# Halo attention moved into the attend stage of an eight-core attention and convolution kernel

## The chip, the cores and the metric

The kernel runs on the 8 cores of one Trainium2 chip. Each core runs the same program on two of the sixteen blocks of 128 tokens; the cores exchange nothing. The metric is the device time in microseconds of the slowest core.

## What is computed

A trunk of two layers over 2048 tokens with 16 meta tokens ahead of them (T = 2064 keys), width 1024. Layer 0 is latent attention with 16 heads and a gate, layer 1 a gated causal convolution of width 3. Cut to what matters:

```python
proj = h @ w_in                                   # c_q 384, c_kv 256, k_rope 32, z 1024
q = rms_norm(c_q) @ w_uq                          # 16 heads of 64 + 32 (roped)
c_kv = rms_norm(c_kv)
k_nope, v = c_kv @ w_uk, c_kv @ w_uv              # 16 heads of 64 each
s = (q_nope . k_nope + q_rope . k_rope) * scale   # masked where the key's chunk is later
o = softmax(s) @ v
h1 = layer_norm(alpha * h + (o * silu(z)) @ w_o)
b, c, u, z = split(h1 @ conv_w_in)                # the convolution looks 2 tokens back
h2 = layer_norm(alpha * h1 + (b * conv3(c * u) * silu(z)) @ conv_w_out)
```

Because the convolution looks two tokens back, a core needs layer 0 also for the two tokens ahead of each of its two blocks. These are the halo: 4 tokens, with 16 heads 64 rows (`HROWS`). Columns of a core's own tokens number 2 x 130 = 260 (`OC`).

## The kernel before

All arithmetic is in fp32. Almost every product is made of three matmuls on rounded parts (`split_matmul`: hi x hi, hi x lo, lo x hi), so each operand is first split: a copy rounds it to `hi` and a subtraction leaves `lo`. The program is a row of stages, each a block of its own, in which all engines meet at the end; `program` calls them in order.

**Project** (to about 115 us) makes latents, the compressed queries and the gates silu(z). The latents `lat_d` and the gates `zs_d` are also written to DRAM.

**Attend** (about 115 to 410 us) goes over heads. For each head there are 8 chunks of scores in three units (A's early keys, B's early keys, and both blocks' later keys as one unit for A). Each engine follows a fixed string (`TENSOR_ORDER`, `SCALAR_ORDER`, `VECTOR_ORDER`), one letter an item; the n-th appearance of a letter is item n. TensorE: `q`, `k`, `v` make queries, keys and values of a head, pair or group of heads from latents; `S` makes a chunk of scores into one of the 4 banks of `b_ring`; `T` transposes its exponentials into one of the 3 banks of `b_pool`; `V` weighs values with them into `b_o_ps`. ScalarE: `E` exponentials, `H` and `U` the hi parts of transposed weights and of projections, `O` half of an output copied. VectorE: `M` maxima, `L` and `U` the lo parts, `R` the rotation of a query, `O` outputs added into `own.o` and, for the third unit, folded (line 1000, both inputs in SBUF). Banks of `b_pool` go round over T, q, k and v items in TensorE's order, and an item waits until the item three before it has been taken (`pool_free`). Heads are not normalised here: `own.o` holds three units (A early, B early, A late) with their maxima in `nmax` and their sums in `csum`. GpSimd splits the weights of q, k and v, adds the rotated halves of queries and, behind the last query, prepares `w_uk` (`uk_hi`, `uk_lo`) for `halo_queries`, by which TensorE turns the 64 halo queries into latent space just before the last V items.

**Halo** (`stage_halo`, about 410 to 447 us) is attention of the 64 halo rows in latent space: scores against the latents (256) and the roped keys in 5 parts, a mask added by one more matmul a part, one softmax over all keys, its transposes, the sum over the latents (loaded back from DRAM and split), and the product with `w_uv`. Meanwhile the unit weights of all heads are made by VectorE, transposed, written to DRAM and read back over all partitions (`wide`); three multiplications bring `own.o` to its softmax, and gates are multiplied in. Between its parts TensorE runs 53 matmuls whose output nobody reads (`keep_clock`, line 66). At the end SyncE loads the first three tiles of `w_mix`.

**Mix** (about 447 us to the end) multiplies the gated output by `w_o`, normalises, and runs the convolution layer.

## Time and profile before

| | us |
|---|---|
| runs of the kernel: median of 3 | 624.42 (623.72 to 624.83) |
| the profiled execution | 623.36 |
| its span on the slowest core (core 5) | 621.8 |
| spans of all cores | 616.4 to 621.8 |
| TensorE busy in the span | 578.6 (93%) |
| VectorE busy | 464.4 (75%) |
| ScalarE busy | 390.6 (63%) |
| GpSimd busy | 157.1 (25%) |

The profile shows one execution on its slowest core. Times in a row are microseconds from the first instruction. Matmuls are pipelined: the duration in a row (0.28 us for 256 columns) contains the time in which the next one has already begun, so the price of a matmul is the distance between two starts. PE is TensorE's matmul, PEld its weight load, DVE is VectorE, ACT is ScalarE, POOL is GpSimd. L numbers are lines of the kernel.

### The profile page before, as it was taken

The numbers are of one execution on the slowest core, as the hardware profiler recorded it, in microseconds if no ns is written. First come the engines' busy times: TensorE is split into PE (matmuls) and PEld (weight loads), VectorE is DVE, ScalarE is ACT, GpSimd is POOL, SyncE is SP. The second block draws the span as 40 slices with busy tenths as digits, with TensorE's granted clock in tenths as the row PEclk, the third lists the DMA queues.
The fourth block names the chain that finished last, engine by engine and source line by source line (L and its number), as shares of the span: only waits on it lengthen the run. The fifth ranks groups of instructions, "written<-read, shape, count | busy, mean of one in ns | idle before, by whom it ended". The sixth has DMA issues, their size and how long they took to land. (4 is left out here: it accounts for less than half of the span.)

```text
span 621.8 us, 13854 instructions; the slowest of 8 cores (616.4 to 621.8 us)
## 1 busy us (share of the span) xinstructions
PE 578.6 (93%) x4209; PEld 544.6 (88%) x4209; DVE 464.4 (75%) x852; ACT 390.6 (63%) x888; POOL 157.1 (25%) x153
## 2 busy tenths in 40 slices
PE   6899988699999999999999999889899799999992
PEld 5899988699999999999999999757698799999991
DVE  3766677458988988799978999933778685666765
ACT  4477655447877888688877898654445554444434
POOL 5225180454022123112132121503315300000042
PEclk9999998999999999999999999979999899999996
DMA  8666754301000010001000001048495066556502
GB/s 192 198 200 191 226 144 132 83 23 31 23 14 23 27 27 15 1 23 31 23 14 23 15 2 66 3 129 238 147 294 166 27 176 197 177 184 187 169 2 67
DMA packets 23239, 60.77 MB, mean 98 GB/s; under 512 B 3116, under 2 KB 11100, under 8 KB 22236
## 3 DMA queue, kind: packets, MB, share of 16 engines
q1 hardware_dynamic: 22736, 59.29, 32.3%
q10 hardware_dynamic: 432, 0.59, 0.4%
q8 instruction: 37, 0.61, 0.4%
q14 instruction: 34, 0.28, 0.2%
HBM read 55.51 MB, written 4.37 MB: 96 GB/s over the span
## 5 line engine op out<-in xcount | busy, mean ns | idle before, releaser
L804 ACT ACTIVATE room<-b_ring,neg_max 128x384 f32<-128x384 f32 (+2 forms) x128 | 74.5, 584 | 11.4 <-DVE neg_max L965 10.0
L58 PE MATMUL m_banks<-m_h_hi,m_w_hi 128*128 128x260 f32 x256 | 73.1, 285 | 3.2 <-DVE m_h_lo L1578 2.7
L60 PE MATMUL m_banks<-m_h_hi,m_w_lo 128*128 128x260 f32 x256 | 73.0, 285 | 0.0
L59 PE MATMUL m_banks<-m_h_lo,m_w_hi 128*128 128x260 f32 x256 | 72.9, 285 | 0.0
L962 DVE TENSOR_REDUCE b_cmax<-b_ring 128x1 f32<-128x384 f32 (+2 forms) x128 | 68.8, 553 | 2.2 <-PE b_ring L60 1.3
L910 PE MATMUL b_pool<-identity,room 128*128 128x128 f32 (+1 forms) x416 | 63.2, 273 | 2.4 <-DVE b_pt_lo L987 1.7
L747 POOL TENSOR_TENSOR spare<-spare,b_q_sines 32x260 f32<-32x260 f32 x16 | 11.8, 736 | 181.8 <-DVE spare L975 181.8
L910 PEld LDWEIGHTS b_pool<-identity,room 128*128 128x128 f32 (+1 forms) x416 | 48.2, 136 | 10.0 <-issue 5.5
L423 DVE TENSOR_TENSOR p_tile_lo<-room,p_tile_hi 128x1024 fp32r<-128x1024 f32 (+2 forms) x30 | 37.3, 1247 | 25.7 <-ACT p_tile_hi L284 24.9
L987 DVE TENSOR_TENSOR b_pt_lo<-b_pool,b_pt_hi 128x384 fp32r<-128x384 f32 x96 | 51.5, 552 | 5.2 <-ACT b_pt_hi L815 4.5
L815 ACT ACTIVATE b_pt_hi<-b_pool 128x384 fp32r<-128x384 f32 x96 | 45.3, 491 | 13.0 <-PE b_pool L910 12.3
L58 PEld LDWEIGHTS m_banks<-m_h_hi,m_w_hi 128*128 128x128 f32 x256 | 48.8, 190 | 3.7 <-issue 3.7
L284 ACT ACTIVATE p_tile_hi<-room 128x1024 fp32r<-128x1024 f32 (+2 forms) x30 | 29.1, 976 | 32.7 <-PE p_banks L60 31.0
L58 PE MATMUL b_ring<-k_hi,b_q_hi 128*128 128x384 f32 (+2 forms) x128 | 48.4, 378 | 0.7 <-DVE b_q_lo L982 0.5
L60 PEld LDWEIGHTS m_banks<-m_h_hi,m_w_lo 128*128 128x128 f32 x256 | 48.9, 191 | 0.0
L59 PEld LDWEIGHTS m_banks<-m_h_lo,m_w_hi 128*128 128x128 f32 x256 | 48.9, 191 | 0.0
L982 DVE TENSOR_TENSOR k_lo<-b_pool,k_hi 64x416 fp32r<-64x416 f32 (+1 forms) x80 | 46.7, 583 | 2.6 <-ACT k_hi L832 1.0
L832 ACT ACTIVATE k_hi<-b_pool 64x416 fp32r<-64x416 f32 (+1 forms) x80 | 40.8, 510 | 10.5 <-PE b_pool L60 8.3
L1414 ACT ACTIVATE m_w_hi<-room 128x1024 fp32r<-128x1024 f32 x29 | 30.4, 1056 | 26.9 <-PE m_banks L60 26.9
L58 PE MATMUL p_banks<-p_wkv_hi,p_tile_hi 128*128 128x288 f32 (+1 forms) x136 | 41.3, 304 | 6.4 <-DVE p_wkv_lo L428 3.2
L1561 DVE TENSOR_TENSOR m_w_lo<-room,m_w_hi 128x1024 fp32r<-128x1024 f32 x29 | 36.2, 1251 | 13.8 <-ACT m_w_hi L1414 13.8
L58 PE MATMUL b_pool<-b_wv_hi,lat_hi 128*128 128x256 f32 (+1 forms) x136 | 39.8, 292 | 4.1 <-POOL b_wv_lo L762 3.9
(314 smaller groups left out, 1892.3 us busy)
## 6 DMA issues: line engine op xcount, KB each, us to landing
room<-w_mix SPq DMA_DIRECT2D x30, 512.0 KB, 4.6
m_raw<-w_mix SPq DMA_DIRECT2D x18, 512.0 KB, 4.7
room<-x_keys SPq DMA_DIRECT2D x14, 512.0 KB, 4.8
room<-w_own SPq DMA_DIRECT2D x11, 512.0 KB, 4.4
spare<-w_uq SPq DMA_DIRECT2D x16, 192.0 KB, 2.5
latents<-p_kv SPq DMA_DIRECT2D x3, 512.0 KB, 6.6
room<-unit_weights SPq DMA_DIRECT2D x2, 768.0 KB, 8.5
spare<-w_kv SPq DMA_DIRECT2D x4, 288.0 KB, 6.9
```

Source lines behind the costliest of these rows:

```text
L58: nc.tensor.matmul(out, w_hi, x_hi, start=start, stop=False)
L59: nc.tensor.matmul(out, w_hi, x_lo, start=False, stop=False)
L60: return nc.tensor.matmul(out, w_lo, x_hi, start=False, stop=stop)
L423: nc.vector.tensor_tensor(t_lo[:, i % SPLIT1, cols], raw[:, i % RAW1, cols], t_hi[:, i % SPLIT1, cols].bitcast(F32), ALU.subtract).then_in ...
L804: nc.scalar.activation(p[:, at:at + w], ring[:, n % RING, 0:w], ACT.Exp, bias=own.nmax[:, u, h:h + 1], accum_out=own.csum[:, u, h, x:x + 1 ...
L815: nc.scalar.activation(to, of, ACT.Copy).then_inc(pt_hi_done, 1)
L832: nc.scalar.activation(to, of, ACT.Copy).then_inc(up_hi, 1)
L910: last = nc.tensor.transpose(bank[0:keys, c * P:c * P + P], p[:, at + c0:at + c0 + keys], ident[:, :])
L962: nc.vector.tensor_reduce(cmax[:, unit % 2, x:x + 1], ring[:, n % RING, 0:w], AX, ALU.max).then_inc(m_step, 1)
L982: nc.vector.tensor_tensor(to, of, hi.bitcast(F32), ALU.subtract).then_inc(up_split, 1)
L987: nc.vector.tensor_tensor(to, of, hi.bitcast(F32), ALU.subtract).then_inc(pt_split, 1)
L1561: nc.vector.tensor_tensor(w_lo[:, w % SPLIT4], raw[w % RAW4], w_hi[:, w % SPLIT4].bitcast(F32), ALU.subtract).then_inc(w_split, 1)
```

## The change

`stage_halo` is gone. Its work becomes items of the attend stage, with letters of their own in the three orders and in a fourth string for GpSimd (`POOL_TAIL`); all three orders are new from their first letter on. Queries have 4 slots (`QSLOTS`) in place of 2, so that they can be made earlier.

- TensorE's new items: `h` the halo's latent queries (as before, at another place and into a bank of `b_pool`), `a` their transposes, `x` the scores in 5 parts, `y` the transposes of the exponentials, `z` the sum over latents in 3 parts, `o` transposes of the result, `u` the product with `w_uv`, `w` the unit weights of a pair of heads. All of them take a bank of `b_pool`.
- The mask is no matmul of its own any more: four spare rows of the keys hold the halo's mask, and the same rows of the halo queries the marks (`halo_marks`).
- `z` multiplies hi and lo weights side by side (128 stationary columns) with a hi latent, and the hi weights with the lo latent: 2 matmuls a block in place of 3; VectorE adds the two halves (`add_ol`).
- `u` gives the result already transposed: 48 matmuls with 8 moving columns each, in place of 12 with 512 columns, two copies and 8 transposes.
- The unit weights are made in three batches of heads (0 to 11, 12 and 13, 14 and 15); ScalarE repeats those of a pair over 64 columns, three fp32 matmuls with the identity spread them over partitions (`widen`), and VectorE multiplies the pair's outputs from PSUM (`normalise`). The way through DRAM is gone.
- GpSimd splits the latents in 6 parts and folds and gates 7 of the 8 pairs (`gate`); the fold of line 1000 stays where it was.
- `w_mix`'s first three tiles and the split `w_uv` have places of their own, so the first tile can be loaded during attend, the other two once `w_uv` is split. `keep_clock` remains only in mix.

```diff
...
 KCH = 416
 KPARTS = -(-T // KCH)
+QSLOTS = 4
+HALO_PARTS = [[1, 2, 3, 4], [5, 6, 7, 8], [9, 10, 11, 12], [13, 14, 15, 16], [0]]
+L_PARTS = [[1, 2, 3], [4, 5, 6], [7, 8, 9], [10, 11, 12], [13, 14, 15], [16, 0]]
...
 TENSOR_ORDER = (
...
-    "TSkkSVTkSVTSTSkSkqSTVVSSTSTVVTSTSTSVTSTTSVVTSTTSSVVTVTSTTVVTTTVVVTVV"
...
+    "vqTSSTVTVTSTSkSkqVVTVTSTkSTTVSVSTSkTVVSVTSkSVSTvVSvSTqSTTSvSTTSVkSvqSTSTkkVkSkvSTVSTTqVVSTSTSvSTVwTTVVwTSSVVTSwvTSvSvSTS"
+    "TSwhTwTVaSTkxTVTTVkSxwSVTkkxTSSkTVxSxSTTVSTySVVySTTSzTSTVVSTySTVTSTVTVyzSTTVSVyTTVVTVTzwVoVwu"
 )
 SCALAR_ORDER = (
...
-    "HHHEEHOEHHHEOHHEHOHO"
...
+    "EHHyeEEyOHHEeeHEHEOHEyHvHHwHEOyEEeHHEOHyEHEbvOHHowpO"
...
 VECTOR_ORDER = (
...
-    "LMULMMLLLMOMLLLOMMLMLMLLOMLLLOLLLOLO"
...
+    "MOUURLOMLLUMUMLMLOLMUMLOLMMUMLOUMMULRMLMLUUMMLLMUURMLMULUUMbUUULOMMLLRcLOULULMMwMLMOLwMLLMwMUMLUULMMMLwOLwLMaMLULmLbMLUO"
+    "wcLmMUULMMmULOmmMMLMLMLyyOLMMLzMLLMOLMyLMLLvOLyzMLLMOLbyLicOLzLwvpOwgf"
+)
+POOL_TAIL = (
+    "GGGLLGLLLLGGGG"
 )
...
+            def gates(m):
+                if m >= 2:
+                    sp.wait_ge(gated, m - 1)
+                sp.dma_start(zs[:, m % 2], own.zs_d[:, m]).then_inc(zs_in[m % 2], 16)
+
+            def latents(n):
+                b0, b1 = L_PARTS[n][0], L_PARTS[n][-1]
+                if n == 0:
+                    sp.wait_ge(ql_made, 1)
+                if n >= 2:
...
+            gates(1)
+            latents(0)
+            latents(1)
+            for n in range(2, len(L_PARTS)):
+                if n == 4:
+                    sp.wait_ge(h_scores, len(HALO_PARTS))
+                    sp.wait_ge(up_made, len(UPS))
+                    sp.dma_start(uv_raw, ins["w_uv_all"]).then_inc(uv_in, 16)
+                    sp.dma_start(own.mix_raw[:, 0:KD * P], ins["w_mix"][0]).then_inc(own.mix_in[0], 16)
+                gates(n)
+                latents(n)
+            gates(PAIRS - 2)
+            gates(PAIRS - 1)
+            sp.wait_ge(uv_split, 2)
+            for i in range(1, EARLY4):
+                sp.dma_start(own.mix_raw[:, i * KD * P:(i + 1) * KD * P], ins["w_mix"][i]).then_inc(own.mix_in[i], 16)
 
         @block.gpsimd
...
+            def split_latents(n):
+                pool.wait_ge(l_in[n % 2], 16 * loads_till(n))
+                if n == 0:
+                    pool.wait_ge(up_made, len(UPS))
+                if n >= 2:
+                    pool.wait_ge(ol_made, (n - 2) // 2 + 1)
+                for hi, lo, of in l_cells(n):
+                    round_hi(nc, hi, l_raw(n)[:, of], zero[:, 0:1]).then_inc(l_hi_done, 1)
+                pool.wait_ge(l_hi_done, parts_split(n + 1))
+                for hi, lo, of in l_cells(n):
+                    nc.gpsimd.tensor_tensor(lo, l_raw(n)[:, of], hi.bitcast(F32), ALU.subtract).then_inc(l_split, 1)
...
+            def gate(i):
+                last = i == PAIRS - 1
+                if not last:
+                    pool.wait_ge(weighted, i + 1)
+                    nc.gpsimd.tensor_tensor(own.o[:, i, 0:P], own.o[:, i, 0:P], own.o[:, i, 2 * P:3 * P], ALU.add).then_inc(folded, 1)
...
+                pool.wait_ge(own.halo_gates, i + 1)
+                nc.gpsimd.tensor_tensor(two_blocks(own.o[:, i, 0:2 * P]), two_blocks(own.o[:, i, 0:2 * P]), zs[:, i % 2].rearrange("p (a t) -> p a t", t=SEG)[:, :, HALO:], ALU.mult).then_inc(gated, 1)
+
+            queries()
+            key_weights()
+            for letter, n in numbered(POOL_TAIL):
+                {"L": split_latents, "G": gate}[letter](n)
 
...
+            def repeat_weights(i):
+                act.wait_ge(joined, [2 * i < of.stop for of in BATCHES].index(True) + 1)
+                if i:
+                    act.wait_ge(widened, i)
+                else:
+                    act.wait_ge(up_made, UP_AT["q", HEADS - 1, 0] + 1)
+                nc.scalar.activation(own.wide[:, :].rearrange("p (u h c) -> p u h c", u=UNITS, h=2),
+                                     w_[:, :, 2 * i:2 * i + 2].rearrange("p u (h c) -> p u h c", c=1).to_broadcast([P, UNITS, 2, 64]), ACT.Copy).then_inc(repeated, 1)
...
+            def score_halo(n):
+                k0, keys = in_part[n]
...
+                out = pool_bank(("x", n))[0:HROWS, 0:keys]
+                for k in range(KKV):
+                    split_matmul(nc, out, ql_parts[0][:, k], ql_parts[1][:, k], own.lat_hi[:, k, k0:k0 + keys], own.lat_lo[:, k, k0:k0 + keys], k == 0, False)
+                roped = own.k_hi[NOPE:P, 0, k0:k0 + keys], own.k_lo[NOPE:P, 0, k0:k0 + keys]
+                split_matmul(nc, out, *qr_parts, *roped, False, True).then_inc(h_scores, 1)
...
+            def weigh_halo(n):
+                bank_free(("z", n))
+                bank = pool_bank(("z", n))
+                blocks = [(m, j, b) for m in (2 * n, 2 * n + 1) for j, b in enumerate(L_PARTS[m])]
+                pe.wait_ge(l_split, parts_split(2 * n + 2))
...
+                for m, j, b in blocks:
+                    rows = key_cols(b)[1]
+                    hi, lo = l_pair(m, j)
+                    both = pt_pair(b, rows)
+                    first, final = b == blocks[0][2], b == blocks[-1][2]
+                    if not first:
+                        nc.tensor.matmul(bank[0:HROWS, 0:KVL], both[:, 0:HROWS], lo[0:rows], start=False, stop=False)
+                    last = nc.tensor.matmul(bank[:, 0:KVL], both, hi[0:rows], start=first, stop=final)
+                    if first:
...
+            def halo_values(_):
+                pe.wait_ge(ol_split, KKV)
...
+                for i in range(PAIRS):
+                    cols = slice(i * 2 * HR, (i + 1) * 2 * HR)
+                    for k in range(KKV):
+                        of = slice(i * P, i * P + P)
+                        last = split_matmul(nc, pool_bank(("u", 0))[:, cols], own.uv_hi[:, k, of], own.uv_lo[:, k, of], ql_parts[0][:, k, cols], ql_parts[1][:, k, cols], k == 0, k == KKV - 1)
...
+            def widen(i):
+                pe.wait_ge(repeated, i + 1)
+                bank_free(("w", i))
+                for u in range(UNITS):
+                    last = nc.tensor.matmul(pool_bank(("w", i))[:, u * P:(u + 1) * P], own.wide[:, u * P:(u + 1) * P], ident[:, :], start=True, stop=True)
+                last.then_inc(widened, 1)
+
...
-def stage_halo(nc, own, ins):
...
+            def units_apart(n):
+                of = BATCHES[n]
+                n0, n2 = own.nmax[:, 0, of], own.nmax[:, 2, of]
+                dve.wait_ge(m_done, UNITS * of.stop)
+                then(nc.vector.tensor_tensor(e_[:, 2, of], n0, n2, ALU.min))
+                nc.vector.tensor_tensor(e_[:, 0, of], e_[:, 2, of], n0, ALU.subtract).then_inc(apart, 1)
+                nc.vector.tensor_tensor(e_[:, 1, of], e_[:, 2, of], n2, ALU.subtract).then_inc(apart, 1)
+
+            def unit_weights(n):
+                of = BATCHES[n]
+                dve.wait_ge(exps, PER_HEAD * of.stop)
+                then(nc.vector.reduce_sum(sums[:, :, of], own.csum[:, :, of, :], axis=AX))
+                dve.wait_ge(weights_exp, n + 1)
+                then(nc.vector.tensor_tensor(sums[:, 0, of], sums[:, 0, of], e_[:, 0, of], ALU.mult))
+                then(nc.vector.tensor_tensor(sums[:, 2, of], sums[:, 2, of], e_[:, 1, of], ALU.mult))
+                then(nc.vector.tensor_tensor(sums[:, 0, of], sums[:, 0, of], sums[:, 2, of], ALU.add))
+                then(nc.vector.reciprocal(sums[:, 0:2, of], sums[:, 0:2, of]))
+                then(nc.vector.tensor_tensor(w_[:, 0, of], e_[:, 0, of], sums[:, 0, of], ALU.mult))
+                then(nc.vector.tensor_tensor(w_[:, 2, of], e_[:, 1, of], sums[:, 0, of], ALU.mult))
+                nc.vector.tensor_copy(w_[:, 1, of], sums[:, 1, of]).then_inc(joined, 1)
...
+            def normalise(i):
+                dve.wait_ge(widened, i + 1)
+                dve.wait_ge(o_read, 4 * i + 4)
+                dve.wait_ge(o_folded, 2 * i + 2)
+                nc.vector.tensor_tensor(own.o[:, i, :], own.o[:, i, :], pool_bank(("w", i))[:, 0:UNITS * P], ALU.mult).then_inc(weighted, 1)
+
+            def gate_last(_):
+                i = PAIRS - 1
+                dve.wait_ge(weighted, i + 1)
+                then(nc.vector.tensor_tensor(own.o[:, i, 0:P], own.o[:, i, 0:P], own.o[:, i, 2 * P:3 * P], ALU.add))
+                dve.wait_ge(zs_in[i % 2], 16 * (i // 2 + 1))
+                nc.vector.tensor_tensor(two_blocks(own.o[:, i, 0:2 * P]), two_blocks(own.o[:, i, 0:2 * P]), zs[:, i % 2].rearrange("p (a t) -> p a t", t=SEG)[:, :, HALO:], ALU.mult)
...
+            def halo_out(_):
+                outputs = pool_bank(("u", 0))[:, 0:PAIRS * 2 * HR].rearrange("p (i c) -> p i c", c=2 * HR)
+                dve.wait_ge(halo_made, 1)
+                dve.wait_ge(own.halo_gates, PAIRS)
+                dve.wait_ge(gated, PAIRS - 1)
+                for e, rows in ((0, slice(0, 64)), (1, slice(64, P))):
+                    nc.vector.tensor_tensor(own.o[rows, :, 2 * P:2 * P + HR], outputs[rows, :, e * HR:(e + 1) * HR], zh[rows, :, :], ALU.mult).then_inc(dve_step, 1)
+                    steps[0] += 1
+                dve.wait_ge(dve_step, steps[0])
...
         stage_mix(nc, own, ins, out)
...
```

## Rows read from the trace of the kernel before

**Rows 1.** Busy time by engine in four stretches; columns: stretch, its length, engines, granted clock.
```profile
170.00:210.00 40.00, 39.80 (x292) 38.17 (x292) 33.95 (x79) 30.29 (x87) 8.85 (x10) 1.00 0.05 15
370.00:390.00 20.00, 19.70 (x139) 18.14 (x138) 18.67 (x42) 17.03 (x49) 2.94 (x8) 1.00 0.15 54
390.00:400.00 10.00, 8.35 (x58) 6.98 (x56) 9.57 (x16) 6.49 (x19) 8.09 (x2) 1.00 0.00 0
...
410.00:447.00 37.00, 33.77 (x198) 24.15 (x198) 20.44 (x39) 17.12 (x32) 10.40 (x3) 0.91 0.66 196
```

**Rows 2.** The longest wait of TensorE from 130 to 400 us: us in total, times, longest.
```profile
PE b_pool L910 <- DVE b_pt_lo L987: 1.5, 2, 1.3
```

**Rows 3.** Timeline of TensorE where attend ends, halo runs and mix begins.
```profile
407.16 1.12 PE L929 MATMUL b_o_ps<-b_late,b_v 128*128 128x256 f32 x8
410.04 0.31 PE L1144 MATMUL h_banks<-identity,halo_latent_queries 64*128 64x64 f32 x2 [1.77 <-PEq L635]
...
447.57 3.20 PE L66 MATMUL m_banks<-o,identity 128*128 128x256 f32 x8 [1.46 <-PEq L1016]
```

**Rows 4.** Timeline of VectorE: last of attend, a chained pair, last of halo.
```profile
409.43 0.29 DVE L1000 TENSOR_TENSOR o<-spare 64x128 f32<-64x128 f32 x1
...
412.91 0.18 DVE L1228 TENSOR_TENSOR h_sums<-h_sums,h_e 128x16 f32<-128x16 f32 x1 [0.17 <-DVE h_sums L1226]
413.19 0.17 DVE L1229 TENSOR_TENSOR h_sums<-h_sums,h_e 128x16 f32<-128x16 f32 x1
...
446.62 0.55 DVE L1277 TENSOR_TENSOR o<-h_banks,h_zs 64x16 f32<-64x16 f32 x4
```

**Rows 5.** Timeline of TensorE, start to start: transposes, 512 columns, 256 columns, transposes of 64.
```profile
396.66 0.52 PE L910 MATMUL b_pool<-identity,room 128*128 128x128 f32 x3 [0.17 <-DVE b_late L987]
396.94 0.48 PE L58 MATMUL b_ring<-k_hi,b_q_hi 128*128 128x512 f32 x1
...
423.69 0.39 PE L60 MATMUL h_banks<-lat_hi,h_ql_lo 128*64 128x512 f32 x1
423.92 0.39 PE L58 MATMUL h_banks<-lat_hi,h_ql_hi 128*64 128x512 f32 x1
...
434.20 0.28 PE L58 MATMUL h_banks<-h_l_hi,h_pt_hi 128*64 128x256 f32 x1
434.32 0.28 PE L59 MATMUL h_banks<-h_l_lo,h_pt_hi 128*64 128x256 f32 x1
...
444.87 0.46 PE L1204 MATMUL h_banks<-identity,h_l_raw 64*128 64x64 f32 x4
445.26 0.85 PE L66 MATMUL h_banks<-lat_hi 128*128 128x256 f32 x5
```

**Rows 6.** The same in the mix stage: fp32 matmuls with the means, four instructions for two.
```profile
478.22 1.04 PE L1497 MATMUL m_banks<-m_sq,m_means 128*128 128x260 f32 x4
479.09 0.60 PE L1520 MATMUL m_banks<-m_y,m_means 128*128 128x260 f32 x2
```

**Rows 7.** Timeline of GpSimd: a rounding of 2048 columns, one split of 512.
```profile
120.23 1.04 POOL L76 TENSOR_TENSOR b_wv_hi<-spare,zero 128x512 fp32r<-128x512 f32 x1 [1.62 <-DMA spare<-w_uv]
121.42 1.27 POOL L762 TENSOR_TENSOR b_wv_lo<-spare,b_wv_hi 128x512 fp32r<-128x512 f32 x1
...
389.87 3.60 POOL L76 TENSOR_TENSOR b_v<-spare,zero 128x2048 fp32r<-128x2048 f32 x1 [7.05 <-DMA spare<-w_uk_t]
```

**Rows 8.** Timeline of VectorE: the folding of an odd head's output, twice.
```profile
390.57 3.05 DVE L1000 TENSOR_TENSOR o<-spare 64x128 f32<-64x128 f32 x1
...
401.50 0.28 DVE L1000 TENSOR_TENSOR o<-spare 64x128 f32<-64x128 f32 x1
```

**Rows 9.** VectorE by line, shapes apart, 130 to 400 us; columns: count, busy us, mean ns, idle before.
```profile
L987 DVE TENSOR_TENSOR b_pt_lo<-b_pool,b_pt_hi 128x384 fp32r<-128x384 f32 x93 | 50.0, 552 | 5.2 <-ACT b_pt_hi L815 4.5
...
L982 DVE TENSOR_TENSOR b_q_lo<-spare,b_q_hi 96x260 fp32r<-96x260 f32 x15 | 8.1, 540 | 0.3 <-ACT b_q_hi L832 0.3
L1000 DVE TENSOR_TENSOR o<-spare 64x128 f32<-64x128 f32 x14 | 7.1, 507 | 1.5
```

More of the change, by code:

```diff
@@ L651, in stage_attend @@
         cmax, zero = sb("b_cmax", [P, 2, PARTS]), own.zero
+        zs, zh = sb("b_zs", [P, 2, OC]), sb("b_zs_halo", [P, PAIRS, HR])
+        tops, part_sums, row = sb("b_tops", [HROWS, len(HALO_PARTS)]), sb("b_part_sums", [HROWS, len(HALO_PARTS)]), sb("b_row", [HROWS, 3])
+        neg_max, row_sum, inv_sum = (row[:, n:n + 1] for n in range(3))
+        sums, e_, w_ = sb("b_sums", [P, UNITS, HEADS]), sb("b_e", [P, 3, HEADS]), sb("b_w", [P, UNITS, HEADS])
+        uv_raw = own.mix_raw[:, KD * P:KD * P + KKV * D]
         ring = ctx.enter_context(nc.psum_tensor("b_ring", [P, RING, 512], F32))
@@ new lines, in turn_halo @@
+            def turn_halo(n):
+                pe.wait_ge(h_exps, n + 1)
+                bank_free(("y", n))
+                for j, b in enumerate(HALO_PARTS[n]):
+                    k0, rows = key_cols(b)
+                    last = nc.tensor.transpose(pool_bank(("y", n))[0:rows, j * HROWS:(j + 1) * HROWS], s[:, k0:k0 + rows], ident[0:HROWS, 0:HROWS])
+                last.then_inc(h_turned, 1)
+            def weigh_halo(n):
[3 more added lines that the diff above has]
+                pe.wait_ge(l_split, parts_split(2 * n + 2))
+                pe.wait_ge(h_split, max(m for m, part in enumerate(HALO_PARTS) if any(b in part for _, _, b in blocks)) + 1)
+                for m, j, b in blocks:
[7 more added lines that the diff above has]
+                    if first:
+                        nc.tensor.matmul(bank[0:HROWS, 0:KVL], both[:, 0:HROWS], lo[0:rows], start=False, stop=False)
+                last.then_inc(ol_made, 1)
@@ L1249, in _ @@
-            late_l(0)
-            for n in range(parts):
-                for j, (of, rows, blocks) in enumerate(turned_views(n)):
-                    dve.wait_ge(pt_hi_done, views_done(n))
-                    nc.vector.tensor_tensor(pt_lo[rows, blocks], of, pt_hi[rows, blocks].bitcast(F32), ALU.subtract).then_inc(pt_split, 1)
-                if n == 1:
-                    late_l(1)
-            dve.wait_ge(exped, parts)
-            then(nc.vector.reduce_sum(row_sum, part_sums[:, :], axis=AX))
@@ L1286 @@
+            for letter, n in VECTOR_STEPS:
+                {"M": top, "R": rotate, "U": project_lo, "L": turned_lo, "O": output, "a": ql_low, "m": halo_top, "y": halo_lo, "b": units_apart, "c": unit_weights,
+                 "w": normalise, "g": gate_last, "z": add_ol, "i": halo_sums, "p": ol_low, "v": uv_low, "f": halo_out}[letter](n)
 LAYERS = 2
```

497 lines of the change are left out of this document (209 added, 288 removed).

## The prediction

> **What bounds the kernel now.** I read the busy time by stretch first, then the waits of TensorE, then the timelines of two engines around the halo stage. In the middle of attend TensorE is busy in 39.80 of 40.00 us at the full granted clock, and VectorE in 33.95 [rows 1]; the longest wait of TensorE over 270 us is 1.5 us in total [rows 2]. So attend is bound by TensorE's work: what is put into it costs its own price there, unless another engine becomes late. VectorE is the one to watch: 18.67 of 20 us from 370 us on and 9.57 of 10 after that, where TensorE has only 8.35 [rows 1]. The halo stage is bound by its chain of dependences: GpSimd, VectorE and ScalarE are each far from full, and a part of TensorE's 33.77 us is filler of `keep_clock`, at a mean granted clock of 0.91 [rows 1].
>
> **What is removed.** The last product of attend begins at 407.16 and ends at 408.28 [rows 3]; VectorE's last fold of attend ends at 409.72, and its last gating of the halo stage at 447.17 [rows 4]. The difference, 37.45 us, is what goes: the stage, one meeting of all engines, its table load, the way of the unit weights through DRAM. Nothing else ran in that time, so all of it is on the path. The fixed start of mix stays, with its 1.46 us of idle TensorE [rows 3].
>
> **What is added to TensorE**, by distances between starts. 512 columns cost 0.23 us, 256 columns 0.12, four transposes of 64 columns 0.39, so 0.10 each [rows 5]. An fp32 matmul of 260 columns costs 0.87 / 2 = 0.43 [rows 6], so one of 128 columns an estimated 0.21.
> - `x`: 4 parts of 9 matmuls with 512 columns, 8.3; the part of the meta keys has 9 with 16 columns, at most 0.10 each, 0.6 taken. 8.9.
> - `y`: 17 transposes, 1.7. `a` and `o`: 4 more, 0.4.
> - `z`: 34 matmuls of 256 columns, 4.1.
> - `u`: 48 matmuls with 8 moving columns and 128 stationary ones. The trace has none of that form. From below, three transposes with a 128-column load take 0.28, so 0.09 each; from above, 0.12 with 256 columns [rows 5]. Between 4.3 and 5.8; I take 5.0, nearer the transposes, because here too the load is the larger part.
> - `w`: 24 fp32 matmuls of 128 columns, 5.1; from above, if part of the price is fixed, 0.28 each, 6.7; from below 0.17, 4.1.
> - Change of kind: the first matmul behind transposes costs 0.32 where the next of its group costs 0.23 [rows 5], so 0.08 for each of the 25 new items, 1.7 with those that have it already in their price left out.
>
> Together 26.9 us. `h` costs the same in its new place. The bounds of `u`, `w`, of the small part and of the changes of kind give 23.5 to 29.5.
>
> **The tail.** Before, 1.44 us lie between the last product and the last fold (408.28 to 409.72). After, `w7` and `u` follow the last V, and while they run (5.7 us) output, fold, `normalise` (0.55, as a VectorE operation of 384 columns [rows 9]) and `gate_last` are done. Behind `u` come only the two small multiplications of `halo_out`, like those at 446.62 [rows 4], some 0.5 us. Gain 0.9.
>
> **Work that is hidden, and its cover.** ScalarE gets about 17 us (five copies and five exponentials of scores, five hi parts, eight repeats, `w_uv`'s hi part), about 0.5 us each by VectorE's comparable rows, in a stretch where it was busy in 17.03 of 20 us before new TensorE time is added [rows 1]; it stays below TensorE. VectorE gets about 26 us: eight `normalise` 4.4, the three batches of unit weights with some 11 chained steps at 0.28 [rows 4] 9.2, maxima 3, the `ol` additions 2.5, the lo parts of `w_uv` 2.4, the rest 4.5. GpSimd splits 4352 columns of latents at (1.04 + 1.27) / 512 [rows 7], 19.6 us, and folds and gates about 10. It waited most of the time before (8.85 us busy of 40 [rows 1]), so its own time is covered; but L4 and L5 can begin only when `z1` has freed their cells, and take about 6.5 us, while TensorE has about 7.5 us of other work between `z1` and `z2`. The cover is thin there. SyncE's queue: the DMAs of latents, gates, `w_uv` and tile 0 of `w_mix` are in line; each later load of latents waits for a split, and those of gates queue behind. At 15 to 54 GB/s the DMA is nearly idle in this stretch [rows 1], so size is no matter. Tiles 1 and 2 of `w_mix` wait for the second `uv_low`, close to the end, but are not used until some 5 us into mix; I cost them at nothing. If the cover fails, ScalarE waits for them at the start of mix, at most 4 us.
>
> **The port that VectorE shares.** The fold on line 1000, alone, takes 0.28 us; at 390.57 it took 3.05 and ended at 393.62 [rows 8]. A GpSimd rounding ran from 389.87 to 393.47 [rows 7]. So a VectorE operation with two inputs in SBUF waits for the end of GpSimd's. Over 14 folds of attend the mean is 0.507 [rows 9], so 0.22 us lost on each. The Trainium skill, SBUF — State Buffer, "Who interferes with whom", states it as a rule: a VectorE instruction with two SBUF inputs contends with a GpSimd instruction that reads SBUF, and the later fully blocks. The trace agrees, 0.28 against 3.05 us; by the page alone each such step could cost a whole GpSimd instruction. The change sends about 33 such steps (five per batch of unit weights and three before it, folds, `uv_low`, `gate_last`) into a stretch where GpSimd is busy about half of the time with operations of about 1.3 us: an expected 0.35 us each, 12 us for VectorE. Its slack: the last 97 us of attend become 124, VectorE's 82 to 90 us (85 to 93%) become 108 to 116. So 8 to 16 us are free, and most of it is absorbed. Not absorbed is the last batch `c2`: it waits for the last exponential, stands in front of `z2`, the last L, `v1` and `p`, and so of `u`, and in its time GpSimd runs L5 and the gates. I take 2.5 us for all late steps at the end, from 0 to 8.
>
> **Sum.** -37.45 + 26.9 - 0.9 + 2.5 = -8.95. From 623.36 of the profiled execution to 614.4; that execution lies 1.06 below the median of the runs, so 615.5 against 624.42. The other parts of attend have new orders too, but with 0.2 us idle in 40 there is nothing to win in them, and I expect the same fill.
>
> **Rivals.**
> - *No stall at all, and cheap short matmuls.* For it: the old last stretch leaves TensorE 1.65 us idle in 10 [rows 1], which new items could fill. Against: VectorE is nearly full there. -37.45 + 23.5 - 0.9 = -14.9, so 609.6. Chance 0.15.
> - *The softmax's chain stalls TensorE in its queue.* The old stage had to fill its waits: 53 fillers of 256 columns at 0.12 are 6.4 us, and TensorE was idle in 3.2 of its 37.0 us [rows 1]. In the new order TensorE passes `y0` about 3.1 us behind `x4`, and copy, maximum, exponential of 512 columns and their signals need about 2.7. If those waits return in `a` to `x0`, `x4` to `y0`, `z2` to `o` and `o` to `u`, they cost 9.6 in place of 2.5: 622.6. Everything behind the waiting item stops with it, S and T of the heads too. For it: an engine's order is fixed, so an error in one wait isn't made good. Against: between most steps lie 2 to 5 us of other items. Chance 0.18.
> - *VectorE becomes the bound* (slower). Place: from the first batch of unit weights to the end. Price: 33 steps with a mean block b, less the slack of 12. It decides once 33b - 12 is over the 11.4 us that the rest of the sum gains, so b above 0.71. At 0.9 it gives 624.42 - 11.4 + 17.7 = 630.7. For it: 3.05 us once, and GpSimd's operations follow one another closely. Against: the mean was 0.22 at a GpSimd share of 22%. Chance 0.09.
> - *Nearly all is given back* by both of these in part: 623 to 625. Chance 0.03.
>
> **Numbers.** The forecast has 0.55 and gives 615.5, its own range 612 to 619. The range for 8 in 10 goes from 609.5, the first rival, to 622.5, the second. A measurement of this kernel can't tell less than 0.2% from no change. Faster 0.88, same 0.03, slower 0.09.
>
> **What would show it.** Attend ends near 438 us (mix's first TensorE row near 438.5 against 447.57), with TensorE's idle in its last 60 us below 5 us. `u` takes 4.3 to 5.8 us, an fp32 matmul of `w` near 0.21. Waits of TensorE for `b_e`, `b_w` or `halo_latent_queries` of VectorE, or two-input steps of 1 us and more in rows where GpSimd runs, show the port. TensorE waiting above 1 us at `y0`, `z2` or `o` shows the chain. The prediction is wrong if attend's middle loses its fill under the new orders, or if mix begins at a lower clock or waits for tiles 1 and 2.

## The result, and the profile after

The changed kernel took 633.13 us (median of 8 runs, 631.67 to 650.03) beside 624.31 us for the kernel before (8 runs, 623.47 to 624.87): ratio 1.0142, interval 1.0127 to 1.0157. Slower, where 615.5 and faster were predicted. The profiled execution took 632.65 us. The ratios leave runs out in which a die was disturbed; where the granted clock itself is the question, I count every run.

First the page of the changed kernel: its busy line, and the granted clock in 40 slices.

```profile
span 631.0 us, 14052 instructions; the slowest of 8 cores (613.4 to 631.0 us)
...
PE 592.0 (94%) x4207; PEld 562.1 (89%) x4207; DVE 468.3 (74%) x882; ACT 387.1 (61%) x894; POOL 179.2 (28%) x192
...
PEclk8999998899999999999999999997787888888887
```

The cores spread over 17.6 us, and the clock stands at 8 tenths to the end of mix. So I looked at two cores by stretch: core 5, which was also the slowest of before, and core 7, the slowest of after. Columns as in [rows 1].

```profile
core 5 of [0, 1, 2, 3, 4, 5, 6, 7], span 618.4 us
...
370.00:390.00 20.00, 20.00 (x118) 15.43 (x117) 15.40 (x38) 12.99 (x32) 0.89 (x2) 1.00 0.15 47
...
410.00:420.00 10.00, 9.01 (x69) 8.07 (x67) 9.71 (x19) 7.64 (x21) 5.42 (x5) 1.00 0.28 81
420.00:430.00 10.00, 7.23 (x53) 6.19 (x52) 8.31 (x25) 5.72 (x15) 5.64 (x10) 1.00 0.10 28
430.00:440.00 10.00, 9.81 (x48) 9.57 (x47) 4.16 (x10) 1.39 (x5) 2.43 (x4) 0.52 0.30 107
...
500.00:540.00 40.00, 40.00 (x336) 40.00 (x335) 27.34 (x40) 18.85 (x26) 0.00 (x0) 1.00 0.66 194
```

```profile
core 7 of [0, 1, 2, 3, 4, 5, 6, 7], span 631.0 us
...
440.00:450.00 10.00, 8.95 (x39) 8.10 (x40) 5.40 (x12) 6.71 (x12) 0.34 (x2) 0.57 0.41 127
450.00:460.00 10.00, 10.00 (x77) 10.00 (x77) 6.15 (x8) 3.19 (x3) 2.33 (x2) 0.83 1.00 321
500.00:540.00 40.00, 40.00 (x302) 40.00 (x302) 24.29 (x36) 17.90 (x24) 0.00 (x0) 0.81 0.61 177
```

Attend is as full as forecast, then two things happen. On every core the clock stands at its half level (0.50, 1.2 GHz) for some time between 428 and 449 us. On cores 0, 1, 6 and 7 it then rises to 1.00 for 3 to 4 us and drops to 0.81 for the rest of mix: 302 matmuls in 40 us where core 5 does 336. These four cores have a mean clock of 0.92 to 0.93 over the whole kernel, the others 0.97. In the timed runs two to eight cores showed the lower mean, in all 8 runs (I call such cores low below); a mean does not tell where the clock was lost.

The tail of attend (from the last V to mix), TensorE of core 5; it answers to [rows 3]:

```profile
428.77 0.91 PE L1189 MATMUL b_pool<-identity,unit_weights_wide 128*128 128x128 f32 x6 [1.55 <-DVE b_late L1233]
429.43 0.72 PE L1108 MATMUL b_o_ps<-b_late,b_v 128*128 128x256 f32 x4
430.34 0.37 PE L1171 MATMUL b_pool<-identity,halo_latent_queries 64*128 64x64 f32 x2 [0.19 <-DVE b_late L1233]
430.64 1.22 PE L1108 MATMUL b_o_ps<-b_late,b_v 128*128 128x256 f32 x4
431.66 1.48 PE L1189 MATMUL b_pool<-identity,unit_weights_wide 128*128 128x128 f32 x6
432.80 0.35 PE L58 MATMUL b_pool<-b_v,uv_hi 128*128 128x8 f32 x1
433.01 0.35 PE L59 MATMUL b_pool<-b_v,uv_hi 128*128 128x8 f32 x1
...
442.82 0.35 PE L60 MATMUL b_pool<-b_v,uv_lo 128*128 128x8 f32 x1
444.23 3.58 PE L66 MATMUL m_banks<-o,identity 128*128 128x256 f32 x8 [1.05 <-PEq L642]
447.54 0.39 PE L58 MATMUL m_banks<-m_g_hi,m_w_hi 128*128 128x260 f32 x1
```

The row at 407.16 in [rows 3] holds the last two V items, four matmuls each, 0.12 us apart, so the last V began near 407.6. Now it starts at 430.64, 23.0 us later. But `u` starts its 48 products 0.21 us apart and needs 10.2 us, so mix begins only 3.3 us earlier (444.23 against 447.57). The longest of what TensorE waited for between 330 and 447 us on this core (total, times, longest):

```profile
PE b_pool L1089 <- DVE b_pt_lo L1233: 1.9, 2, 1.0
PE b_pool L1189 <- DVE b_late L1233: 1.6, 1, 1.6
PE m_banks L66 <- PEq L642: 1.1, 1, 1.1
PE b_pool L1089 <- DVE b_v L1271: 0.5, 1, 0.5
```

The waits for `b_pt_lo` and `b_late` are waits for VectorE, but none is of the size that the rivals gave. And VectorE, in the last batch of unit weights and behind `u`:

```profile
422.38 0.90 DVE L1277 TENSOR_TENSOR b_e<-neg_max 128x2 f32<-128x2 f32 x1
...
425.51 0.58 DVE L1288 TENSOR_TENSOR b_sums<-b_sums 128x2 f32<-128x2 f32 x1
...
434.54 0.43 DVE L1305 TENSOR_TENSOR o<-o,b_zs 128x256 f32<-128x256 f32 x1 [0.17 <-DVE o L1303]
443.42 0.41 DVE L1339 TENSOR_TENSOR o<-b_pool,b_zs_halo 64x32 f32<-64x32 f32 x2 [8.46 <-PE b_pool L60]
```

VectorE stands idle for 8.46 us because it has nothing left but the outputs of `u`: the tail is `u` alone.

### The profile page after: what moved, and what is told of

It reads as the page before. It is cut to its first block and busy times, and to the rows that moved or that the text cites. A ratio compares the mean times of both kernels' runs of the same rounds, so it can differ in the third digit from the quotient of the medians.

```text
span 631.0 us, 14052 instructions; the slowest of 8 cores (613.4 to 631.0 us)
## 1 busy us (share of the span) xinstructions
PE 592.0 (94%) x4207; PEld 562.1 (89%) x4207; DVE 468.3 (74%) x882; ACT 387.1 (61%) x894; POOL 179.2 (28%) x192
## 5 line engine op out<-in xcount | busy, mean ns | idle before, releaser
L58 PE MATMUL m_banks<-m_h_hi,m_w_hi 128*128 128x260 f32 x256 | 78.3, 306 | 2.7 <-DVE m_h_lo L1640 2.4
L59 PE MATMUL m_banks<-m_h_lo,m_w_hi 128*128 128x260 f32 x256 | 78.0, 305 | 0.0
L60 PE MATMUL m_banks<-m_h_hi,m_w_lo 128*128 128x260 f32 x256 | 77.9, 304 | 0.0
L58 PEld LDWEIGHTS m_banks<-m_h_hi,m_w_hi 128*128 128x128 f32 x256 | 56.1, 219 | 3.1 <-issue 3.1
L59 PEld LDWEIGHTS m_banks<-m_h_lo,m_w_hi 128*128 128x128 f32 x256 | 56.1, 219 | 0.0
L60 PEld LDWEIGHTS m_banks<-m_h_hi,m_w_lo 128*128 128x128 f32 x256 | 56.0, 219 | 0.0
L1476 ACT ACTIVATE m_w_hi<-first_mix_raw 128x1024 fp32r<-128x1024 f32 x29 | 30.4, 1055 | 32.8 <-PE m_banks L60 32.8
L1623 DVE TENSOR_TENSOR m_w_lo<-first_mix_raw,m_w_hi 128x1024 fp32r<-128x1024 f32 x29 | 35.7, 1234 | 16.6 <-ACT m_w_hi L1476 16.6
L60 PE MATMUL b_ring<-k_hi,b_q_lo 128*128 128x384 f32 (+2 forms) x128 | 43.4, 339 | 0.0
```

The costliest lines, as they stand in the source:

```text
L58: nc.tensor.matmul(out, w_hi, x_hi, start=start, stop=False)
L59: nc.tensor.matmul(out, w_hi, x_lo, start=False, stop=False)
L60: return nc.tensor.matmul(out, w_lo, x_hi, start=False, stop=stop)
L1623: nc.vector.tensor_tensor(w_lo[:, w % SPLIT4], raw[w % RAW4], w_hi[:, w % SPLIT4].bitcast(F32), ALU.subtract).then_inc(w_split, 1)
```

## The experiments

Below, "the record" is the first measurement, of the section above. The experiments ran in five groups, each timed together with the kernel before on one chip: e1 to e4 on a first, e5 to e8 on a second, e9 to e12 on a third, e13 to e16 on a fourth, e17 and e18 on the first again. On which chip the first measurement ran is not known.

My theory, *step*: the waits before the last items and the sparse form of `u` let the clock fall to half; mix's dense products then start from half clock, and that brings 0.81 into mix. The rival, *rest*: the chip had its rest in the old halo stage, and without one mix is held at 0.81.

**e1_warm_tail.** Fillers through the tail.

```
WARM = {("w", 6): 10, ("V", 78): 3, ("o", 0): 3, ("u", 0): 6}   # keep_clock ahead of these items
...
if i < PAIRS - 1:
    warm(4)          # behind each pair of u
...
warm(6)              # behind the last item
```

> The changed kernel with fillers (matmuls of 256 columns whose output nobody reads) at the end of attend: 10 ahead of w6, 3 ahead of V78, 3 ahead of o0, 6 ahead of u0, 4 behind each pair of u, 6 behind u. Nothing else changes. Theory step (the lower clock of 0.81 in mix is granted because TensorE comes from half clock straight into mix's dense products on all cores at once): the granted clock of the last stretch of attend stays near 1.00, mix runs at 1.00 on every core, u takes about 9 us with its fillers, and the kernel takes 612 to 618 us. Theory rest (0.81 is granted because 300 us of dense work are no longer followed by a lighter stage): mix stays at 0.81 on half or more of the cores and the time at 630 or above.

619.63 us (4 runs), ratio 0.9924, 0.9897 to 0.9951, 1.6 us over the range given: 56 fillers at 0.12 are up to 6.7 us. The clock is 1.00 on all cores from 400 us through mix, and no run has a low core.

**e2_rest_before_mix.** A rest of TensorE behind `halo_out`.

```
dve.wait_ge(dve_step, steps[0])
for _ in range(34):
    then(nc.vector.tensor_tensor(own.uv_lo[:, 0], own.uv_hi[:, 0].bitcast(F32), own.uv_hi[:, 0].bitcast(F32), ALU.subtract))
```

> The changed kernel with 34 chained VectorE subtractions of 1024 columns (about 1.3 us each, some 43 us) behind the last step of attend, so that TensorE rests ahead of mix. Theory step: mix still begins from half clock, so 0.81 stays on half or more of the cores: about 632 + 43 = 675 us. Theory rest: mix runs at 1.00 on all cores, about 617 + 43 = 660 us.

678.89 us (6 runs); six to eight cores were low in every run (the rest itself lowers every mean, to 0.94 on an undisturbed core), and the profile has about 0.8 in mix on cores 0 to 5 and 1.00 on 6 and 7. Core 1 by stretch:

```profile
core 1 of [0, 1, 2, 3, 4, 5, 6, 7], span 675.6 us
...
440.00:480.00 40.00, 1.93 (x10) 1.84 (x9) 34.77 (x31) 0.00 (x0) 0.00 (x0) 0.50 0.00 0
...
500.00:540.00 40.00, 37.68 (x254) 36.56 (x254) 29.19 (x42) 19.45 (x37) 16.46 (x15) 0.79 0.41 125
```

41 us of rest do not bring 1.00. *Rest* has fallen.

**e3_before_no_fillers.** The kernel before with every `keep_clock(nc, *idle, n)` of its halo stage set to 0, 53 fillers.

> The kernel before with its 53 fillers of the halo stage taken out. Theory step: the halo stage falls to half clock and mix begins from it, so mix gets 0.81 on some or all cores and the time rises by 10 us or more, to 635 or above. Theory rest: mix stays at 1.00, and the time is 624 to 630 (a halo stage partly at half clock).

Two kinds of run: 624.62 to 625.67 in four, 634.23 to 640.71 in eight, in which one or two pairs of cores are low (means of 0.90 to 0.94 where the rest have 0.97); over all 12 the median is 635.73. The profiled one is of the first kind, so where the eight lost their clock was not seen. But it speaks against *step*: on all eight cores the eight fillers with which mix begins take 3.40 to 3.75 us, where they take 1.97 at full clock (e4), and behind them mix has 1.00. Core 5:

```profile
450.00:455.00 5.00, 5.00 (x19) 4.30 (x18) 3.89 (x9) 4.99 (x12) 0.00 (x0) 0.50 0.69 224
```

The kernel before had shown it too, on cores 3 and 5: on core 5 the same eight took 3.20 us [rows 3], and mix then ran at 1.00. These falls cost little by themselves, as the profiled run took 624.88 us.

**e4_row_product.** `u` in another form: latents stationary, `w_uv` moving, as in the old stage. 12 matmuls of 512 columns, two copies, eight transposes, 13 fillers.

```
-for i in range(PAIRS):                      # 48 products of 8 columns
+for n in range(2):
+    cols = slice(n * (D // 2), (n + 1) * (D // 2))
     for k in range(KKV):
-        ... own.uv_hi[:, k, of], own.uv_lo[:, k, of], ql_parts[0][:, k, cols], ql_parts[1][:, k, cols] ...
+        ... ql_parts[0][:, k], ql_parts[1][:, k], own.uv_hi[:, k, cols], own.uv_lo[:, k, cols] ...
+    last.then_inc(rows_made, 1)
+keep_clock(..., 5)
+for i in range(PAIRS):
+    pe.wait_ge(rows_copied, i // (PAIRS // 2) + 1)
+    last = nc.tensor.transpose(ring_23[:, i * HROWS:(i + 1) * HROWS], s[:, i * P:i * P + P], ident[0:HROWS, 0:HROWS])
+last.then_inc(halo_made, 1)
+keep_clock(..., 8)
```

> The changed kernel with the product with w_uv as before the change: 12 matmuls of 512 columns, two copies by ScalarE, 8 transposes, 5 and 8 fillers between and behind, in place of 48 matmuls with 8 moving columns. The stretch from the start of the product to VectorE's last two multiplications falls from 10 us to about 6. Theory step: if the clock stays above half ahead of mix, mix runs at 1.00 and the kernel takes 610 to 616 us; w6 to w7 may still lose the clock, and then 0.81 stays. Theory rest: 0.81 stays, at 626 or above.

616.58 us (4 runs), ratio 0.9884, 0.9859 to 0.9910, no core low. The clock falls on cores 1 and 7 for a few us between 425 and 435 us and is 1.00 on all cores from 435 us through mix. TensorE of core 5:

```profile
430.21 0.74 PE L1113 MATMUL b_o_ps<-b_late,b_v 128*128 128x256 f32 x4
430.78 0.83 PE L1199 MATMUL b_pool<-identity,unit_weights_wide 128*128 128x128 f32 x6
432.17 0.41 PE L58 MATMUL b_ring<-uv_hi,b_v 128*64 128x512 f32 x1 [0.56 <-DVE b_v L1337]
...
435.65 0.96 PE L1191 MATMUL b_ring<-identity,spare 64*128 64x64 f32 x8
436.54 1.23 PE L66 MATMUL b_ring<-k_hi 128*128 128x256 f32 x8
438.07 0.45 PE L66 MATMUL m_banks<-o,identity 128*128 128x256 f32 x1 [0.30 <-PEq L642]
```

From last V to mix it is 7.9 us instead of 13.6.

The next four, on the second chip, were to confirm *step*, and one of them did not.

**e5_row_warm.** e4 and `{("w", 6): 10, ("V", 78): 3, ("o", 0): 3}` fillers ahead of these items.

> The row product of e4_row_product, and besides 16 fillers of 256 columns: 10 ahead of w6, 3 ahead of V78, 3 ahead of o. Nothing of the computation is left out. In e4 two cores showed 0.83 at 425 to 435 us and the first products of w_uv went 0.42 to 0.6 us apart in place of 0.23, some 1.2 us on the core concerned; the fillers stand in waits that are there anyway. If they keep the clock at 1.00: 615.4 to 616.6 us, at most 1.2 us below e4. If they cost their own time (16 at 0.12) instead: 617.5 to 618.5. If a core ever starts mix from half clock, mix shows 0.81 and the time is over 628.

616.30 us (4 runs, 616.07 to 616.42), ratio 0.9865, 0.9851 to 0.9880; clock 1.00 on all cores from 400 to 470 us. The 16 fillers cost nothing; a gain over e4 can't be told either.

**e6_row_rest.** e4 with the rest of e2 cut to `range(10)`.

> e4_row_product and 10 chained subtractions of VectorE (of 1.2 us each as in e2_rest_before_mix) between the last gating and mix: TensorE rests some 12 us and nothing else is changed, no product of 8 columns is in it. Nothing of the computation is left out. Theory step (half clock as dense work begins is what brings 0.81 into mix): half clock at mix's first matmuls, then 0.81 on some pairs of cores for the whole of mix: 616.6 + 12 + 12 to 15, so 640 to 644. Rival, the form of u (48 products of 8 columns leave the chip in a state that lasts; the rest and the half clock are harmless): 1.00 in mix, 616.6 + 12 + 2 for the first matmuls at half clock, so 629 to 631.

628.66 us (5 runs, one of them 648.92 with a die at a lower clock). TensorE of core 5:

```profile
450.41 3.75 PE L66 MATMUL m_banks<-o,identity 128*128 128x256 f32 x8 [13.19 <-PEq L642]
453.72 0.66 PE L58 MATMUL m_banks<-m_g_hi,m_w_hi 128*128 128x260 f32 x1
454.18 0.42 PE L59 MATMUL m_banks<-m_g_lo,m_w_hi 128*128 128x260 f32 x1
...
455.98 0.28 PE L59 MATMUL m_banks<-m_g_lo,m_w_hi 128*128 128x260 f32 x1
```

Mix starts at half clock, its dense products 0.21 us apart, and from 456 us on this core has 1.00, from 460 us all cores. So a start from half clock does not by itself bring 0.81: *step*, as I had put it, fails here too, as in e3.

**e7_row_rest_ramp.** e6 with 48 fillers in the second half of the rest.

> The same rest, but from its middle TensorE runs 48 fillers of 256 columns, so that mix starts with the clock back at 1.00. Nothing of the computation is left out. If what matters is the clock at which the dense products of mix begin: the fillers start at 0.50, end at 1.00, mix shows 1.00: 616.6 + 12 and up to 4 us for fillers that outlast the rest, so 628 to 633. If any rise from half clock on all cores brings 0.81, fillers too: 0.81 in the fillers' end and in the whole of mix, 640 to 647.

Inconclusive: 631.23 and 631.49 us with 1.00 in mix, and 641.30, 661.74 and 668.55 with two to four cores low; of these three there is no profile.

**e8_row_no_fillers.** e4 without its 13 fillers.

> e4_row_product without its 13 fillers (5 ahead of the eight transposes, 8 behind them). Nothing of the computation is left out. The 12 matmuls of 512 columns take some 2.8 us of TensorE at full clock. If it is this denser work alone that keeps the clock: 1.00 at mix's start, 615 to 616.5. If the fillers do it: half clock at mix's start on some cores and 0.81 behind it, 628 to 632, or some runs of each kind as in e3_before_no_fillers.

616.92 us (10 runs), ratio 0.9881, 0.9868 to 0.9894; one run, 625.82, with cores 2 and 3 at 0.93. The denser product alone does not hold the clock: in the profile all eight cores fall for a few us between 425 and 445 us, and three begin mix from there. Core 0, where 1.97 us would be full clock:

```profile
438.43 3.65 PE L66 MATMUL m_banks<-o,identity 128*128 128x256 f32 x8 [1.05 <-PEq L642]
```

It hardly costs time, because the dense product is short, and mix has 1.00 on all cores behind it.

e2 and e6 differ in the form of `u` and in the length of the rest, but also in the chip. The next four were for that, on the third chip.

**e9_after_again.** The changed kernel, not edited.

> The changed kernel, unchanged, beside the next three on one chip: e2_rest_before_mix (u and a rest of 41 us) showed 0.81 in mix, e6_row_rest (row product and a rest of 12 us) did not in 4 of 5 runs, but these ran on two chips. Nothing of the computation is left out. If the form of u or what u does to the clock brings 0.81: again about 633 us with 0.81 in mix in nearly every run. If the first chip did it: 619 to 621, like the undisturbed cores of its first profile (613 to 619 spans).

620.59 us (9 runs, 619.07 to 623.24), ratio 0.9939, 0.9923 to 0.9956. No core low in any run. Core 5, whose half clock in the tail is the same as on the record (0.52 and 0.62 there):

```profile
core 5 of [0, 1, 2, 3, 4, 5, 6, 7], span 619.0 us
...
430.00:440.00 10.00, 9.81 (x50) 9.51 (x49) 4.73 (x11) 1.82 (x5) 2.42 (x4) 0.55 0.32 107
440.00:450.00 10.00, 8.95 (x38) 7.80 (x39) 3.70 (x10) 5.15 (x11) 0.34 (x2) 0.59 0.28 96
...
500.00:540.00 40.00, 40.00 (x336) 40.00 (x335) 26.92 (x38) 19.07 (x28) 0.00 (x0) 1.00 0.64 194
```

On core 7 of the same execution `u` begins at full clock, ten products in 1.11 us:

```profile
434.19 0.25 PE L58 MATMUL b_pool<-b_v,uv_hi 128*128 128x8 f32 x1
...
435.30 0.25 PE L59 MATMUL b_pool<-b_v,uv_hi 128*128 128x8 f32 x1
...
437.35 0.35 PE L59 MATMUL b_pool<-b_v,uv_hi 128*128 128x8 f32 x1
437.56 0.35 PE L60 MATMUL b_pool<-b_v,uv_lo 128*128 128x8 f32 x1
```

Near 437.3 the clock falls in the middle of `u`, between two of its products and with no wait there, and the distance goes from 0.11 to 0.21 us. So the waits ahead of `u` are not all of it.

The same program, the same half clock ahead of mix, and 1.00 in mix: neither `u` nor the start from half clock is enough to bring 0.81.

**e10_row_rest_again.** The edit of e6.

> e6_row_rest once more (row product, then 10 chained subtractions of VectorE, a rest of TensorE of 12 us), on the same chip as e9_after_again. Nothing of the computation is left out. Form of u guilty: 628 to 629 with 1.00 in mix after the start at half clock. Start of dense work at half clock guilty, with the chip deciding how often: about as many runs with 0.81 as e9_after_again has, at 640 and more.

629.82 us (4 runs), no core low.

**e11_row_long_rest.** e4 with e2's rest, `range(34)`.

> e4_row_product with the 34 chained subtractions of e2_rest_before_mix, a rest of 41 us, and no product of 8 columns anywhere. Nothing of the computation is left out. Form of u guilty: 616.6 + 41 + 2, so 657 to 661, 1.00 in mix. The length of the time at half clock guilty (in e2 some 50 to 60 us, in after 12 to 15, in e6 14 to 16): 0.81 in mix as in e2, 672 to 680.

663.79 us (4 runs, one of them 695.97 with four cores low), 1.00 in mix in the profile after 50 us at 0.50, so a long time at half clock is not enough either. It is 3 us over the range given for that.

**e12_u_then_fillers.** The changed kernel with `keep_clock(..., 40)` behind the last item.

> The changed kernel with 40 fillers of 256 columns behind u and nothing else: u runs at half clock as before, but the clock is back at 1.00 before mix begins. Nothing of the computation is left out. The fillers add some 6 us. If only the clock at which mix begins matters: 1.00 in mix, 624 to 628. If the 48 products of 8 columns at half clock leave something behind, or any rise from half clock on all cores does it: 0.81 in mix, 637 to 641.

627.78 us (5 runs), no core low. e9 on this chip has no 0.81 either, so it tells only that the 40 fillers cost 7.2 us.

The changed kernel's own time now differed from group to group. So the next group paired it with the edits of e12, e6 and e5, on the fourth chip.

**e13_after_third.** Not edited.

> The changed kernel, unchanged, on whichever chip this call gets. Nothing of the computation is left out. On the first chip 9 of 9 runs had mix at 0.81 on two to eight cores (633 us), in e9_after_again on another chip 0 of 9 (620.6). If the chip decides: one of these two, 619 to 623 or 631 to 635, in nearly all of its runs. If it is chance from run to run: some of each.

624.94 us over 10 runs: five at 621.04 to 621.81, five at 628.08 to 642.96 with two or four cores low. But here the kernel before did the same in 12 of its 29 runs (632.30 to 647.34).

**e14_u_then_fillers.** The edit of e12.

> e12_u_then_fillers again (40 fillers behind u, mix starts at 1.00), paired with e13_after_third. Nothing of the computation is left out. On a chip where e13 shows 0.81: 627 to 629 if the clock at mix's start decides, 638 to 641 if any rise from half clock does it. On a chip where e13 shows 1.00 it tells nothing: 627 to 629.

627.74 us, 2 of 10 runs with cores low.

**e15_row_rest.** The edit of e6.

> e6_row_rest again (row product, a rest of 12 us, mix starts at half clock), paired with e13_after_third. Nothing of the computation is left out. On a chip where e13 shows 0.81: 640 to 644 if the start of mix from half clock is what brings it, 628 to 630 if the products of 8 columns are. Where e13 shows 1.00: 628 to 630.

630.52 us, 3 of 9 runs with cores low. Its profile caught one of them, and shows where. Core 4:

```profile
core 4 of [0, 1, 2, 3, 4, 5, 6, 7], span 637.8 us
...
40.00:60.00 20.00, 20.00 (x137) 19.94 (x137) 10.74 (x19) 14.96 (x33) 10.68 (x9) 0.81 0.65 187
...
170.00:175.00 5.00, 5.00 (x33) 4.86 (x32) 3.91 (x10) 3.83 (x10) 0.00 (x0) 0.81 0.01 2
...
560.00:620.00 60.00, 59.42 (x493) 59.14 (x493) 41.18 (x58) 25.84 (x35) 5.75 (x7) 1.00 0.46 139
```

Here 0.81 held on cores 4 and 5 from 28 to about 177 us: it began in the project stage, which no kernel of this study edits, and went on through the first 60 us of attend. Mix had 1.00. A low mean clock so does not show that mix was at 0.81, on this chip or on another.

**e16_row_warm.** The edit of e5.

> e5_row_warm again (row product and fillers, no half clock anywhere near mix), paired with e13_after_third. Nothing of the computation is left out. 615.8 to 616.8 on every chip and no core at 0.81, if it is the fall to half clock that opens the way to 0.81; over 625 in some runs on a chip where e13 shows 0.81, if the removal of the halo stage as such (less rest for the chip) does.

617.10 us, 2 of 10 runs with cores low (625.15 and 626.57); ratio 0.9882, 0.9844 to 0.9920.

The last two ran on the chip of e1 to e4.

**e17_after_fourth.** Not edited.

> The changed kernel, unchanged, on whichever chip this call gets, because the chip of e13 to e16 showed pairs of cores at a mean clock near 0.93 in runs of every kernel, the one before too, and so told nothing of mix. Nothing of the computation is left out. 619 to 622 with 1.00 in mix, or 631 to 635 with 0.81 in mix, in nearly all runs of it.

620.85 us (4 runs, 620.07 to 621.45), ratio 0.9938, 0.9923 to 0.9953, no core low, although e2 had low cores in every run on this same chip.

**e18_row_rest.** The edit of e6.

> e6_row_rest again, paired with e17_after_fourth. Nothing of the computation is left out. If e17 shows 0.81 in mix: 640 to 644 if the start of mix from half clock is what brings it, 628 to 631 if it is the products of 8 columns. If e17 shows 1.00: 628 to 631.

630.17 us (4 runs), no core low.

**What follows.** The changed kernel with 1.00 in mix takes 620.6 to 620.9 us on two chips (and 621.0 to 621.8 in five runs of e13 on another). That is 12.3 to 12.5 below the record, 4.2 to 4.3 below the kernel before in the same groups, and 4.3 above e4 on the same chip (620.85 against 616.58).

What makes 0.81 appear in mix is open. It was seen there in two profiles, of the record and of e2, and every run of both had low cores; the chip alone does not decide it, since e2 had it and e17 had not on the same chip. In the first group the kernels differed sharply: no low core in the 8 runs of e1 and e4, whose clock was 1.00 as mix began; six of six runs of e2 and eight of twelve of e3, whose clock had fallen; of 13 runs of the kernel before three had a whole die low and none a single pair. Against a rule made of that stand the changed kernel itself, whose clock falls on all cores and which had no low core in 13 runs of e9 and e17; e16, whose clock never falls in its profile and which had two low runs of 10; and the kernel before in the last group, with one run of nine with a low pair (635.73) on the first chip. So how readily 0.81 comes differs from group to group. That a held clock protects against it where it comes readily is what the first group suggests; no other group repeats it, the changed kernel was not timed in that one, and it is not shown.

## Why the prediction was wrong

**What is removed** stands. The stage, its meeting and its table load are gone, and nothing came in their place.

**What attend gains in work** was sized well. The forecast for the shift of the last V is its 26.9 us less `u` (5.0) and the last `w` (0.7), plus 2.5 for late steps: 23.7. Measured on the same core: 23.0. Its terms: three fp32 matmuls of `w` with the change of kind take 0.69 us at full clock (382.31 to the next start at 383.00, core 5), where 0.71 was taken. The 0.32 us behind the change of kind is the step from 396.94 to 397.26 in the trace of before. `u`, 48 products of 128x128 weights and 8 columns, is 0.11 apart at full clock (e9, core 7), 5.3 in all against 5.0. Late steps: from 130 us to the end of the last V, TensorE of core 5 was idle for 5.7 us, 3.4 before, so 2.3 where 2.5 was taken. The longest single wait was the expected one: 1.55 us for `b_late`, which VectorE made late because the last batch of unit weights (422 to 427 us) stood in front of it.

**The tail is the first step that failed.** The sum gave it 7.2 us from last V to mix (407.6 + 23.7 to the forecast 438.5), by prices read at full clock [rows 5, 6]. I had seen the clock at 0.91 in the old halo stage [rows 1] and its 53 fillers there, and dropped them with the stage as mere cost. That 0.91 is a mean: on core 5 it was 0.50 from 412 to 416 us, around its first waits, and 1.00 from 420 us to the stage's end. What fillers hold up shows in e1, where the same tail with 56 of them stays at 1.00. The new tail has such waits too (1.55 us ahead of `w6`), the clock can fall inside `u` as well (e9, core 7), and here the clock stayed at 0.50 through the whole of `u`. `u` then costs 10.2 in place of 5.3, the last V and `w` 2.2 in place of 1.4: 13.6 us in all, 6.4 more than the sum had. With e4's form it is 7.9. Of the 5.7 us between the two on core 5, 4.3 are left in the medians (e17 against e4).

**The clock of mix is the second, and the larger.** The sum took mix over unchanged, at no cost; that it might begin at a lower clock stands only in the last sentence, without price or chance, and the share for slower (0.09) belonged to another rival. At 0.81 it costs core 7, from its first row of mix, 631.0 - 443.13 = 187.9 us, and core 5 in the same execution 618.4 - 444.23 = 174.2: 13.7 us. Before it was 621.8 - 447.57 = 174.2, so mix at 1.00 is not touched by the change. The loss is 8%, not 19%: these matmuls start 40 / 302 = 0.132 us apart at 0.81 and 40 / 336 = 0.119 at 1.00.

Together: 615.5 + 0.8 (e5 over the forecast) + 4.3 (e9 over e5) + 12.5 (the record over e9) = 633.1. These are differences of medians, so they add up by themselves; what supports them are the rows above. Why mix got 0.81 in the record stays open.

**The rivals** did not come. *Softmax chain*: no wait of TensorE at `y`, `z` or `o` over 0.5 us on core 5; its long ones are for `b_pt_lo` of the heads and `b_late` before `w6`. *VectorE as the bound*: the folds on the line that answers to line 1000 took 0.667 us on average over five, against 0.28 alone [rows 8], a block of 0.39 where 0.35 was expected; it was busy 15.4 of 20 us from 370 us, where 18.67 stood before [rows 1], and full only from 410 to 420 us (9.71 of 10). The shared port shows (0.90 us for a step on two columns that takes 0.16 elsewhere) and cost nothing that TensorE felt beyond the late steps above. *No stall*: there were such steps, 2.3 us. The tiles of `w_mix` came in time: from mix's first row to its first dense product it is 3.31 us before, after and in e4.

What attend gained and lost was read rightly; the sign on record came from a level of the clock in mix that the same program showed in one measurement and was free of in two; in a further one half of its runs had low cores, at a place that no profile caught.

## What to carry to other kernels

Before a stage full of fillers is removed, ask what they held up: price the work that now stands beside the waits at both levels of the clock, and try another form of it (here 12 matmuls of 512 columns for 48 of 8 columns gave back 4.3 us). Give the clock of the following stage its own rival with a price, even when that stage is not edited. And when the granted clock differs between cores doing the same work, time both kernels again on another day or chip before explaining the difference by the edit.
